# Forget-gate prompt attention: the causal mask added by VectorE, tile by tile, instead of by GpSimd

**Trace summary.** The page is one execution under the profiler, slowest core; times in us unless marked ns, Lnnn a source line. Parts: engine busy times, 40 slices in busy tenths (PEclk is TensorE's granted clock), DMA queues, the critical chain, the costliest instruction groups (busy, mean ns, idle before and its releaser), DMA issues. The chain is left out here.

```text
span 3249.9 us, 61888 instructions
## 1 busy us (share of the span) xinstructions
PE 2876.0 (88%) x21709; PEld 1904.5 (59%) x21709; DVE 1743.3 (54%) x4397; ACT 983.9 (30%) x2340; POOL 603.4 (19%) x963
## 2 busy tenths in 40 slices
PE   7899998999998999987767758999898869999977
PEld 3344457999996566654445534666565646666633
DVE  3433236888883566653455565544277645555523
ACT  1000003444443556651223311100065524444311
POOL 0000004223320000001056532000111113333200
PEclk9999998999996799995878878999899979999989
DMA  4455587566542332244689854443322139999552
GB/s 167 164 204 189 176 295 180 144 153 164 139 117 60 78 91 63 71 97 140 237 266 297 285 210 165 156 148 110 96 63 72 41 92 367 358 360 346 212 222 78
DMA packets 335632, 558.50 MB, mean 172 GB/s; under 512 B 71568, under 2 KB 220120, under 8 KB 331741
## 3 DMA queue, kind: packets, MB, share of 16 engines
q1 hardware_dynamic: 252428, 343.63, 34.4%
q0 software_dynamic: 55024, 176.16, 17.2%
q10 hardware_dynamic: 27876, 34.76, 3.1%
HBM read 492.63 MB, written 118.25 MB: 188 GB/s over the span
## 5 line engine op out<-in xcount | busy, mean ns | idle before, releaser
L1398 ACT ACTIVATE cmp_xT<-PS 64x512 f32<-64x512 f32 x260 | 153.9, 592 | 651.0 <-PE PS L1481 649.4
L1513 PE MATMUL PS<-cmp_xd,early 128*128 128x256 f32 (+1 forms) x1088 | 259.8, 379 | 0.0
L1398 DVE COPY cmp_xT<-PS 64x512 f32<-64x512 f32 x260 | 179.2, 689 | 56.1 <-PE PS L1481 51.4
L1513 PEld LDWEIGHTS PS<-cmp_xd,early 128*128 128x128 f32 x1088 | 196.4, 195 | 20.3
L1418 POOL DMA_DIRECT2D cmp_pairs<-in_cache_nsa x256 | 151.5, 599 | 297.9 <-issue 286.6
L2194 POOL DMA_DIRECT2D s_fox_kv<-in_cache_fox x256 | 137.6, 538 | 259.3 <-PE PS L2478 219.0
L1206 DVE CUSTOM_DVE_ANT_0 pa_S<-PS,pa_tb 128x128 f32<-128x128 f32 (+3 forms) x352 | 134.3, 419 | 94.7 <-PE PS L1090 79.9
L1296 ACT ACTIVATE pa_S<-pa_S,pa_st 128x63 f32<-128x63 f32 (+8 forms) x288 | 155.8, 544 | 17.8 <-DVE pa_st L1229 17.5
L2194 POOL DMA_DIRECT2D s_sel_kv<-in_cache_nsa x256 | 137.6, 537 | 89.5 <-issue 69.3
L1481 PE MATMUL PS<-ident,cmp_pairs 128*128 128x128 f32 x1040 | 140.0, 280 | 12.1 <-DMA cmp_pairs<-HE 6.5
L2443 PE MATMUL PS<-ident,s_fox_kv 128*128 128x128 f32 x1024 | 139.9, 281 | 7.1 <-DMA s_fox_kv<-in_cache_fox 4.1
(11 more groups left out here) (529 smaller groups left out, 5649.6 us busy)
## 6 DMA issues: line engine op xcount, KB each, us to landing
s_fox_kv<-in_cache_fox POOLq DMA_DIRECT2D x256, 256.0 KB, 7.4
s_fox_kv<-in_cache_fox SPq DMA_DIRECT2D x256, 256.0 KB, 9.1
cmp_pairs<-in_cache_nsa SPq DMA_DIRECT2D x256, 128.0 KB, 4.1
cmp_pairs<-in_cache_nsa POOLq DMA_DIRECT2D x256, 128.0 KB, 4.5
s_sel_kv<-in_cache_nsa POOLq DMA_DIRECT2D x256, 128.0 KB, 5.1
s_sel_kv<-in_cache_nsa SPq DMA_DIRECT2D x256, 128.0 KB, 5.0
out_dil_sample<-in_cache_dil_w SPq DMA_DIRECT2D x8, 4088.0 KB
HE<-even_o ACTq DMA_DIRECT2D x56, 256.0 KB, 2.1
```

The costliest lines, as they stand in the source:

```text
L1398: last = nc.vector.tensor_copy(dst, x) if l else nc.scalar.activation(dst, x, ACT.Copy)
L1513: last = nc.tensor.matmul(dst, weight, src, start=(l == 0), stop=(l == 7))
```

**Timings so far.**

| | us |
|---|---|
| median of 3 runs (3246.89 to 3257.94) | 3256.73 |
| the profiled execution, its own time | 3251.59 |
| its span in the profile | 3249.9 |
| TensorE busy in the span | 2876.0 |
| VectorE busy | 1743.3 |
| ScalarE busy | 983.9 |
| GpSimd busy | 603.4 |

**Computes.**

```python
def fox_attention(q, q_pos, k, v, logf):
    ...
    c = jnp.cumsum(logf.astype(F32), axis=1)
    c_k = c.reshape(B, L, G, R).transpose(0, 2, 3, 1)
    ...
        s = jnp.einsum('bqgrd,blgd->bqgrl', qg, kf) + (c_q - c_k[:, None])
        p, _ = masked_softmax(s, (kpos[None, :] <= pos[:, None])[None, :, None, None, :])
        return (jnp.einsum('bqgrl,blgd->bqgrd', p, vf).reshape(B, Q, H, D),)
```

**Patch.** GpSimd's `mask` and its semaphore `masked` go from use. VectorE gets a `mask` of its own, which adds the mask for both heads of one query tile in one operation (128x256). For the first pair it makes all eight tiles before anything else; then, from the second step of each pair on, it makes one tile of the next pair's `tbd` in each step, after the copies and ahead of the limits, and two in the last step. VectorE itself now waits for the bias to arrive, in the second step of the pair before.

```diff
             @block.gpsimd
             def _(pool):
-                def mask(p):
-                    u = p % 2
-                    pool.wait_ge(b_in[u], 32 * (p // 2 + 1))
-                    if p >= 2:
-                        pool.sem_inc(junk, 1)
-                        pool.wait_ge(s_free, unit_at[TILES * (p - 1)])
-                    for h in range(2):
-                        nc.gpsimd.tensor_tensor(tbd[:, u, h].rearrange("p (n k) -> p n k", n=TILES), tb[:, u, h].rearrange("p (n k) -> p n k", n=TILES),
-                                                E.causal[:].unsqueeze(1).to_broadcast([128, TILES, 128]), ALU.add).then_inc(masked, 1)
-
-                if any_fox:
-                    mask(0)
                 for p in range(NPAIR):
                     c = pairs[p]
-                    if any_fox and p + 1 < NPAIR:
-                        mask(p + 1)
                     pool.wait_ge(fin_ok, 2 * p + 2)
...
                     if n == 0:
-                        if c["kind"] == "fox":
-                            hold(masked, 2 * p + 2)
-                        else:
+                        if c["kind"] != "fox":
                             hold(b_in[u], 32 * (p // 2 + 1))
...
+                def mask(p, a, b):
+                    u = p % 2
+                    hold(b_in[u], 32 * (p // 2 + 1))
+                    for t in range(a, b):
+                        at = slice(128 * t, 128 * t + 128)
+                        V.tensor_tensor(tbd[:, u, :, at], tb[:, u, :, at], E.causal[:].unsqueeze(1).to_broadcast([128, 2, 128]), ALU.add)
+
+                if any_fox:
+                    mask(0, 0, TILES)
+                    dve.drain()
                 for i in range(3):
                     limits(i)
                 for i, (p, n) in enumerate(steps):
                     copies(i)
+                    if any_fox and p + 1 < NPAIR and n:
+                        mask(p + 1, n - 1, n + 1 if n == TILES - 1 else n)
                     if i + 3 < len(steps):
                         limits(i + 3)
```

**Predicted.** In forget-gate prompt attention TensorE is busiest, but VectorE sets the pace in part of each pair. From 3256.73 us, 11 us of waits plus 1.5 us at the start, less 3 to 4 us, about 9 us off: 3248 us, range 3234 to 3262.

**After the run.** About level: a run takes 0.4% less time than it did.

The changed kernel takes 3233.82 us, the median of 17 runs; the kernel before, run beside it, takes 3247.51 us, also the median of 17. The ratio is 0.996, with a 95% interval of 0.995 to 0.997: 13.7 us less, a real gain, and under half a per cent. (The forecast had been set against 3256.73 us, the median of the first three runs of the kernel before.) The profiled execution after the change spans 3234.2 us.

A forecast was written before the change was run, and what follows sets the result against it.

The forecast's parts named there:

- Direction and net size: Forget-gate prompt attention: about 9 us off; faster by over 0.5%: 0.20, within 0.5%: 0.74, slower: 0.06.
- The hold's length: VectorE's scaling of the limits, 404 ns on average against 0.17 us undisturbed: 64 lose about 15 us, some 2.1 us a pair.
- What the hold was worth: TensorE's 21.6 us wait for VectorE's copies of turned tiles: about half of it, 11 us, was to go.
- What the additions cost: 64 mask additions on VectorE, at most 27 us, 23 us inside the loop: 3 to 4 us were to surface.
- That they are spread: VectorE's work grows some 8 us net, but spread over steps with 84 us idle, replacing one lump where TensorE runs short.
- The start: VectorE waits there for a mask of 4.7 us; its own eight operations finish 1 to 2 us sooner, gaining 1.5 us.
- The strongest way to the other side: TensorE's scores wait for nearly all 23 us of additions, the removed stall already hidden: about 3272 us; slower: 0.06.

**Why the prediction was right, and where its terms were off.**

**The main cause.** The kernel became 13.7 us faster (3247.5 to 3233.8 us) because VectorE is no longer held by GpSimd. In the kernel before, a scaling of 128x2 values on VectorE took 2.4 us in place of 0.17 in six of the eight pairs of heads, until GpSimd's second addition of 2.36 us ended. With only that scaling replaced by a reduction, which is not held, and GpSimd's additions left in place, the kernel took 3234.4 us, and the stage (from the first turning of queries on TensorE to the last store) fell from 301.5 to 283.4 us. With the masks of the last six pairs left out, so that neither engine adds from the second pair on, the stage took 283.6 us. So of the 18.1 us that the hold had cost the stage, the change gets back all and pays some 7 us for VectorE's own additions: 11 us net, the 290.5 us seen. The whole time's 13.7 us has an interval of 10 to 16 us, which holds these 11. The 7 us themselves are seen in the stage of one profile each; the whole times of the change and of these two runs (3233.8, 3234.4 and 3233.7 us) do not differ, and why is open.

On this the Trainium skill's page SBUF — State Buffer, section Who interferes with whom, says that a VectorE instruction in a two-port mode (a scaling can be in one) and a GpSimd instruction keep each other out for a whole instruction, that a VectorE instruction with two inputs in SBUF contends with a GpSimd instruction that reads SBUF, and that a reduction never takes part on this chip. The traces agree: 2.4 us for the scaling, 0.15 us for the reduction beside the same addition, and up to 3.4 us for VectorE's additions when GpSimd's were put back. The page names the ports; the traces show the hold alone.

**Direction and net size: right, the size partly by luck.** About 9 us off was forecast, 13.7 measured (11 in the stage). In the stage the hold was worth 7 us more than forecast and the additions cost 3 us more, and the two misses partly cancel. The forecast of 3248 us was set against a first median of 3256.73 us, 9 us above the 3247.51 us that the kernel before has in the later runs; so the time of 3233.82 us lies 0.2 us under the lower end of the range of 3234 to 3262 us, though the saving was near.

**The hold's length: right.** 15 us of held time was read from the mean of 404 ns against 0.17 us; after the change the mean is 169 ns and the group 15.1 us shorter. Two details differ from what was read: the time is not 2.1 us in each pair but 2.2 us in six, 1.6 us in the first and nothing in the last, and the scaling shown began just before GpSimd's second operation (2434.57 against 2434.61 us), not beside it.

**What the hold was worth: mis-sized.** The step was that about half of TensorE's wait of 21.6 us for VectorE's copies would go, 11 us; no row was given for the half. With the hold alone taken away the stage lost 18.1 us. The wait for copies fell to 11.8 us, nearly the half that was forecast, but the forecast counted waits only: the same 2272 matmuls also took 256.4 us in place of 265.2, since TensorE had stood at the 1.2 GHz level in or behind four of its six waits of 2.3 to 2.9 us (granted 0.50 in the 5 us around one of them), and in these six pairs it never did once the hold was gone. By TensorE's busy time an estimated 9 of the 18 us are clock.

**What the additions cost: mis-sized the other way.** 3 to 4 us were to surface; in the stage 6.9 us did, against the run that leaves out the masks of six pairs. Here too only waits had been counted: TensorE is idle 2.2 us longer, and the same matmuls take 4.8 us longer at a lower granted clock (0.96 against 0.97 over the stage). Each addition had the forecast length (415 ns against 421 for the copy it was priced by), and eight in a row take 2.77 us, so the 56 in the loop are some 19 us of VectorE's queue, of which a third showed in the stage.

**That they are spread: right, and it decides.** With all eight in one step, at the place of the hold, the kernel took 3248.1 us, no less than before the change. VectorE's idle time in the stage, over 80 us, says little of whether work fits: the additions fit in small pieces, and not as one lump in the step ahead of the longest limits, the only such place that was tried.

**The start: wrong.** 1.5 us were to be gained there. The first limits do begin 1.7 us sooner after the first turning of queries (8.3 us against 10.0), but by the store of the first pair nothing is left: 57.4 us before, 57.6 us after. The first pair carries a full set of additions for the second, and had been held for only 1.6 us; that these additions took the gain back is not shown by a run of its own.

**The strongest way to the other side** was that the additions surface in full while the hold was already hidden. Neither held: a third of the additions surfaced in the stage, and the hold had cost more than its own length. The time given for it, 3272 us, does not follow from its terms: 23 us on top of the 3256.73 us are 3280 us.

**What to carry to other kernels.**

When a tiny instruction has a mean far above its median, look at what runs on the other engine at those moments: the cure may be another form of that one instruction, which here gave all of the gain without moving any work (3234.4 us, against 3233.8 with the work moved). Price a hold by the wait that it ends in downstream, with the clock that TensorE loses behind it, not by its own length. Work moved to an engine that is idle a third of the time was cheap here in small pieces, and cost the whole gain as one lump in a step that already set the pace (3248.1 us).

**What the runs showed of the hardware.**

Beside a GpSimd addition that reads SBUF, VectorE's additions of scores in PSUM and bias in SBUF, its reductions and its copies out of PSUM ran at their usual length (0.28, 0.16 and 0.68 us), while a scaling of two values per partition took up to 2.46 us (0.17 undisturbed) and an addition of two SBUF tiles up to 3.38 us (0.41 undisturbed). Which of two back-to-back GpSimd additions lets VectorE in differs: a scaling that began in the middle of the first one ended with it (1.05 us), but the six that began less than 0.15 us before the end of the first stood through the whole second one (2.39 to 2.46 us).
